# Hybrid decoder layer on 8 cores: products of own tokens taken unsplit in fp32, more weight slots, and the linear-attention output kept with channels on partitions

### What is the reference?

```python
h = rmsnorm(x)
xa, ga, q, fz, vi, og, gate_a, gate_b = split(h @ w_in)          # w_in 1024 x 8192
ya = rg_lru(causal_dwconv(xa, 4 taps)) * gelu(ga)                # recurrence over all tokens
ob = hgrn2(q, fz, vi)                                            # 8 heads of 128, state over all tokens
yb = rmsnorm_per_head(ob) * g * silu(og)
mix = sigmoid(gate_a) * (ya @ w_branch_a) + sigmoid(gate_b) * (yb @ w_branch_b)
x = x + rmsnorm(mix @ w_out)
up = causal_dwconv(rmsnorm(x) @ w_up, 3 taps)                    # w_up 1024 x 5632
x = x + rmsnorm((gelu(up_gate) * up_val) @ w_down)               # w_down 2816 x 1024
```

### What was edited?

1. Only the tiles of v and of the heads (12 tiles) are still split. All others go to TensorE as they landed, in fp32, with an fp32 activation (`h_own`, `ya`, `yb`, `mix_f`, `g_f`).
2. Two tiles of one row half (column groups 0 and 1) are multiplied together: an own round with the 64 own tokens gives columns 0 to 511 on rows 0 to 63 and columns 512 to 1023 on rows 64 to 127; a halo round has four groups of 32 rows, each with 32 tokens (the two halo tokens and 30 whose results there are not needed) and 256 columns. Norms over such a result add up row halves by a small matmul.
3. The ring has 6 slots from the start, and grows to 14 as memory of the splits and of the heads comes free.
4. The output o of a head is made with channels on partitions; its mean square comes from a matmul with ones, and `yb` needs no transposes.

```diff
-RING, MORE_RING = 4, 8
-PARTS = 3
-SLOTS = [["ga0"], ["q1"], ["ga1"], ["v1"], ["og0", "gA0"], ["og1", "gA1"], ["gB0", "gB1"], []]
+RING = 6
+PARTS = 2
+SLOTS = [["gaa", "gab"], ["oga"], ["ogb"], ["v1"], ["gAa", "gAb"], ["gBa"], ["gBb"], []]
+SPLIT = [n for n, name in enumerate(TILES) if name[0] in "vP"]
+JOIN = ["zb1a", "za0b", "za1b", "zb0b", "zb1b", "out0a", "out1a", "out0b"]
...
+                elif slot in (R_PART0, R_PART0_TOO):
+                    sp.wait_ge(tile_done, TILE[f"P{HEADS - 2}"] + 1)
+                elif slot in (R_PART1, R_PART1_TOO, R_H, R_H_TOO):
+                    sp.wait_ge(tile_done, LAST_P + 1)
+                elif slot in (R_LRU, R_LRU_TOO):
+                    sp.wait_ge(gates_done, 2 * HEADS)
...
-            def half_tile(psum, n, xh, xl, k0, first, last):
-                hi_landed(n)
-                for k in range(KT):
-                    over_hi(psum, n, xh(k0 + k), xl(k0 + k), k, first and k == 0)
-                lo_landed(n)
-                for k in range(KT):
-                    ins = over_lo(psum, n, xh(k0 + k), k, last and k == KT - 1)
-                return ins.then_inc(tile_done, 1)
+            def own_rounds(tiles, x, k0, acc, first, last, blocks=range(KT)):
+                for k in blocks:
+                    for c in range(2):
+                        ins = MM(acc[OWN * c:OWN * c + OWN, :], x[:, k0 + k, HALO:M],
+                                 w_raw[RAW_SLOT[tiles[c]]][:, HALF * k:HALF * k + HALF],
+                                 start=first and k == 0, stop=last and k == KT - 1, skip_group_check=True)
+                return ins
+            def halo_rounds(tiles, x, k0, acc, first, last, blocks=range(KT)):
+                for k in blocks:
+                    for q in range(4):
+                        c = HALF * k + QUART * (q % 2)
+                        ins = MM(acc[Q * q:Q * q + Q, :], x[:, k0 + k, 0:Q],
+                                 w_raw[RAW_SLOT[tiles[q // 2]]][:, c:c + QUART],
+                                 start=first and k == 0, stop=last and k == KT - 1, skip_group_check=True)
+                return ins
...
-                MM(o_p, att[0:M, :], v_own[0:M, P * j:P * j + P], start=True, stop=False)
-                MM(o_p, q_pre[:, :], s_0[:, :], start=False, stop=True).then_inc(o_done, 1)
+                MM(o_p, v_own[0:M, P * j:P * j + P], att[0:M, :], start=True, stop=False)
+                MM(o_p, s_0[:, :], q_pre[:, :], start=False, stop=True).then_inc(o_done, 1)
...
+                MM(o_sum, ones[:, :], o_sq[:, :], start=True, stop=True).then_inc(o_summed, 1)
```

More of the change, by code:

```diff
@@ L39, with pair, up_pair @@
 LAST = PRE - (NT - 1) * P
-COLS = 64
 HALF = D // 2
+QUART = D // 4
 KT = 4
 WT = KT * HALF
-RING, MORE_RING = 4, 8
-PARTS = 3
-SLOTS = [["ga0"], ["q1"], ["ga1"], ["v1"], ["og0", "gA0"], ["og1", "gA1"], ["gB0", "gB1"], []]
+Q = 32
+RING = 6
+PARTS = 2
+SLOTS = [["gaa", "gab"], ["oga"], ["ogb"], ["v1"], ["gAa", "gAb"], ["gBa"], ["gBb"], []]
 N_UPG = 2 * FF // HALF
[L51 to L56, removed]
+PAIRS = N_UPG // 2
+def pair(half):
+    return [f"{half[:-1]}{c}{half[-1]}" for c in range(2)]
+def up_pair(p, h):
+    return [f"up{2 * p + c}{h}" for c in range(2)]
+TILES = ["v0a", "v0b"] + pair("qa") + pair("qb")
+for _j, _fill in enumerate(SLOTS):
+    TILES += [f"P{_j}"]
+    for _f in _fill:
+        TILES += ["v1a", "v1b"] if _f == "v1" else pair(_f)
+for _f in ("zaa", "zba", "zab", "zbb", "outa", "outb"):
+    TILES += pair(_f)
+for _p in range(PAIRS):
+    TILES += up_pair(_p, "a") + up_pair(_p, "b")
+TILES += [f"up{N_UPG - 1}a", f"up{N_UPG - 1}b"]
 TILES += [f"down{g}" for g in range(N_UPG)]
@@ L59, with n_split @@
 N_TILES = len(TILES)
+SPLIT = [n for n, name in enumerate(TILES) if name[0] in "vP"]
+def n_split(n):
+    return sum(m < n for m in SPLIT)
 HPC = 11
@@ L73, with slots, arrivals @@
 GELU_S = 0.7978845608028654
[L76 to L81, removed]
-    return of
[L85 to L93, removed]
-def before(of, n):
-    return max((m for m in range(n) if of[m] == of[n]), default=-1)
+def slots(few, tiles, new_at):
+    turn, of, made = list(range(few)), {}, few
+    for n in tiles:
+        if n in new_at:
+            turn.append(made)
+            made += 1
+        else:
+            turn.append(turn.pop(0))
+        of[n] = turn[-1]
+    return of
+JOIN = ["zb1a", "za0b", "za1b", "zb0b", "zb1b", "out0a", "out1a", "out0b"]
+R_PART0, R_PART0_TOO, R_PART1, R_PART1_TOO, R_H, R_H_TOO, R_LRU, R_LRU_TOO = range(RING, RING + len(JOIN))
+MORE_RING = RING + len(JOIN)
+RAW_SLOT = slots(RING, range(N_TILES), [TILE[n] for n in JOIN])
+PART_SLOT = slots(PARTS, SPLIT, [])
+def before(of, n):
+    return max((m for m in of if m < n and of[m] == of[n]), default=-1)
+def arrivals(n):
+    return 16 * sum(RAW_SLOT[m] == RAW_SLOT[n] for m in range(n + 1))
+READS = [f"v0.{t}" for t in range(NT)] + ["q", "q~", "qT0", "qT1", "ga", "ga~", "gaT0", "gaT1",
+         "og", "og~", "ogT0", "ogT1"] + [f"v1.{t}" for t in range(NT)] + ["gA", "gA~", "gB", "gB~"]
+READ = {n: i + 1 for i, n in enumerate(READS)}
+TURNS = ["q", "ga", "og"]
 def layer(nc, x, mask_in, wts, par, lru, gains, out):
@@ L136, in layer @@
         w_raw = [new(f"w_raw{s}", [P, WT]) for s in range(RING)]
[L137 to L141, removed]
+        off_part = top[0]
+        w_hi, w_lo = [], []
+        for s in range(PARTS):
+            w_hi.append(new(f"w_hi{s}", [P, WT], F32R))
+            w_lo.append(new(f"w_lo{s}", [P, WT], F32R))
+        off_lru = top[0]
         lru_hi = new("lru_hi", [P, HEADS, 2, P], F32R)
@@ L233, in layer @@
         l_h = l_2
-        ya_t = new("ya_t", [P, M])
+        early, _ = over(off_l)
+        g_row = early("g_row", [1, D])
+        ones_row = early("ones_row", [1, P])
+        sp_t = early("sp_t", [P, 8, HEADS])
         assert top[0] <= nc.sbuf_usable_end, (top[0], nc.sbuf_usable_end)
[L237 to L249, removed]
-        assert tail_end[0] <= top[0]
+        tail, tail_end = over(off_t)
+        mix_t = tail("mix_t", [P, HALF + QUART])
+        mix_b = tail("mix_b", [P, HALF + QUART])
+        mix_f = tail("mix_f", [P, KD, M])
+        o_gg = tail("o_gg", [P, HALF + QUART])
+        h2 = tail("h2", [P, HALF + QUART])
+        junk_t = tail("junk_t", [P, HALF + QUART])
+        assert tail_end[0] <= top[0]
+        for s in range(2 * PARTS):
+            w_raw.append(at(f"w_raw{R_PART0 + s}", [P, WT], F32, off_part + WT * 4 * s))
+        for s in range(2):
+            w_raw.append(at(f"w_raw{R_H + s}", [P, WT], F32, off_h + WT * 4 * (2 + s)))
+        for s in range(2):
+            w_raw.append(at(f"w_raw{R_LRU + s}", [P, WT], F32, off_lru + WT * 4 * s))
         bank = [ctx.enter_context(nc.psum_tensor(f"bank{b}", [P, T], F32)) for b in range(8)]
-        B_FZ, B_XA, B_OWN, B_KT, B_S, B_R, B_I = 0, 1, 2, 4, 5, 6, 7
+        B_FZ, B_XA, B_OWN, B_HALO, B_KT, B_S, B_R, B_I = range(8)
         B_TURN = [0, 4, 0, 4]
@@ L397, in hcol @@
             return hc[:, j, c:c + 1]
[L400 to L422, removed]
+        ALL_CONSTS = 11
+        LAST_P = TILE[f"P{HEADS - 1}"]
         @block.sync
@@ L646, in gates, with evacuate_turned @@
+            def evacuate_turned(w, dst):
+                act.wait_ge(turned, TURNS.index(w) + 1)
+                for c in range(2):
+                    A(dst[:, KT * c:KT * c + KT, :].rearrange("p a b -> p (a b)"), bank[B_OWN + c][:, 0:KT * M], ACT.Copy)\
+                        .then_inc(own_read, 1)
             def gates(j):
@@ L866, in _ @@
+            act.wait_ge(x1_rs, 2)
+            for p in range(PAIRS + 1):
+                up_out(p)
+                first_tap(2 * p)
+                if p < PAIRS:
+                    first_tap(2 * p + 1)
+                gelu(2 * p)
+                if p < PAIRS:
+                    gelu(2 * p + 1)
             nc.scalar.preload_act_table_set(SET_EXP)
             act.wait_ge(down_done, 1)
-            A(junk_t[:, 0:HALF], bank[0][:, :], ACT.Square, accum_out=col(ssq, 0)).then_inc(d_squared, 1)
@@ L1097, in yb_low @@
[L1097 to L1103 removed]
+                four = slice(KT * b, KT * b + KT)
+                dve.wait_ge(o_exp, b + 1)
@@ new lines, in tiles_of, with landed, own_product @@
+            def tiles_of(w, h):
+                return [TILE[m] for m in pair(w + h)]
+            def landed(tiles):
+                for n in tiles:
+                    raw_landed(n)
+            def own_product(w, h, prior, between=None):
+                tiles, k0 = tiles_of(w, h), KT * (h == "b")
+                landed(tiles)
+                if h == "a":
+                    pe.wait_ge(own_read, READ[prior[0]])
+                own_rounds(tiles, h_own, k0, bank[B_OWN], h == "a", h == "b")
@@ L1357, in v_product @@
+            def v_product(g, prior, after=None):
+                tiles = [TILE[f"v{g}a"], TILE[f"v{g}b"]]
+                for t in range(NT):
+                    psum = bank[B_OWN + t % 2][:, :]
+                    if t >= 2:
```

(132 more changed lines are left out.)

870 lines of the change are left out of this document (338 added, 532 removed).

### What does the profiler show before the change?

One profiled execution on the slowest core, in us unless ns is written; L12 is line 12 of the kernel. 1 busy time (PEld: TensorE's weight loads), 2 busy tenths in 40 slices (PEclk: granted clock), 3 DMA queues, 4 the chain that ended last, 5 costly groups with the idle time before them and its releaser, 6 DMA issues.

```text
span 386.4 us, 4769 instructions; the slowest of 8 cores (380.6 to 386.4 us)
## 1 busy us (share of the span) xinstructions
PE 365.6 (95%) x1706; PEld 250.9 (65%) x1706; DVE 305.6 (79%) x447; ACT 245.2 (63%) x318; POOL 45.2 (12%) x78
## 2 busy tenths in 40 slices
PE   7999999999999999999999989977999999989994
PEld 4988686867778888768668667633665655545331
DVE  0665987769897805898888988999999999999721
ACT  3465653778775508778777949764567897867311
POOL 1010002040505000501404103110000000000000
PEclk9999999999999999999999999996999999999998
DMA  7993385423536110539259566868499999998961
GB/s 214 322 361 123 123 298 180 165 122 109 219 109 220 60 48 19 215 109 345 91 217 329 173 198 255 327 204 346 142 322 345 349 365 348 354 330 301 303 262 27
DMA packets 13382, 86.46 MB, mean 224 GB/s; under 512 B 1496, under 2 KB 2152, under 8 KB 3375
## 3 DMA queue, kind: packets, MB, share of 16 engines
q1 hardware_dynamic: 12649, 85.63, 63.2%
q10 hardware_dynamic: 710, 0.53, 0.5%
HBM read 85.36 MB, written 0.26 MB: 222 GB/s over the span
## 4 chain that ended last, share of the span: by engine, by line
DVE 48%; PE 37%; issue 7%; ACT 7%; ACTq 1%; POOL 0%; DVEq 0%; POOLq 0%
DVE w_lo L881 24%; PE bank L1318 6%; PE bank L1578 5%; PE bank L1313 5%; PE bank L1314 5%; DVE xc L1016 3%; DVE u_c L1237 3%; ACT w_hi L553 3%; PE bank L1388 3%; PE bank L1392 3%; PE bank L1389 3%; PE bank L1296 3%; DVE l L1040 2%; DVE f_t L996 1%; DVE pq L996 1%
## 5 line engine op out<-in xcount | busy, mean ns | idle before, releaser
L881 DVE TENSOR_TENSOR w_lo<-w_raw,w_hi 128x2048 fp32r<-128x2048 f32 x66 | 149.1, 2282 | 12.6 <-ACT w_hi L553 12.5
L553 ACT ACTIVATE w_hi<-w_raw 128x2048 fp32r<-128x2048 f32 x63 | 118.8, 1908 | 1.3 <-PE bank L1318 1.2
L1313 PE MATMUL bank<-w_hi,h_hi 128*66 128x512 f32 (+1 forms) x144 | 57.8, 401 | 0.0
L1314 PE MATMUL bank<-w_hi,h_lo 128*66 128x512 f32 (+1 forms) x144 | 56.6, 393 | 0.0
L1388 PE MATMUL bank<-h_hi,w_hi 128*128 128x512 f32 x128 | 51.4, 401 | 0.0
L1389 PE MATMUL bank<-h_lo,w_hi 128*128 128x512 f32 x128 | 50.4, 394 | 0.0
L1318 PE MATMUL bank<-w_lo,h_hi 128*66 128x512 f32 (+1 forms) x144 | 39.4, 395 | 1.8 <-DVE w_lo L881 1.8
L1313 PE MATMUL bank<-w_hi,g_hi 128*66 128x512 f32 x88 | 34.8, 396 | 0.3 <-issue 0.3
L1314 PE MATMUL bank<-w_hi,g_lo 128*66 128x512 f32 x88 | 34.6, 393 | 0.0
L1392 PE MATMUL bank<-h_hi,w_lo 128*128 128x512 f32 x128 | 32.4, 395 | 0.0
L1318 PEld LDWEIGHTS bank<-w_lo,h_hi 128*66 128x66 f32 (+1 forms) x144 | 22.6, 159 | 13.4 <-DVE w_lo L881 3.8
(11 more groups left out here) (190 smaller groups left out, 552.7 us busy)
## 6 DMA issues: line engine op xcount, KB each, us to landing
w_raw<-weights_dram SPq DMA_DIRECT2D x77, 1024.0 KB, 7.1
x_in<-x_dram SPq DMA_DIRECT2D x4, 512.0 KB, 11.3
lru_w<-lru_w_dram SPq DMA_DIRECT2D x1, 1024.0 KB, 19.5
v_own<-v_tm ACTq DMA_DIRECT2D x2, 132.0 KB
x<-x_dram SPq DMA_DIRECT2D x1, 264.0 KB
g_post<-gains_dram SPq DMA_DIRECT2D x1, 264.0 KB
g_pref<-gains_dram SPq DMA_DIRECT2D x1, 264.0 KB
valid<-there_dram SPq DMA_DIRECT2D x1, 256.0 KB, 19.5
```

What stands on the lines that cost most here:

```text
L553: A(w_hi[PART_SLOT[n]][:, :], w_raw[RAW_SLOT[n]][:, :], ACT.Copy).then_inc(hi_ready, 1)
L881: V.tensor_tensor(w_lo[PART_SLOT[n]][:, :], w_raw[RAW_SLOT[n]][:, :], w_hi[PART_SLOT[n]][:, :].bitcast(F32), ALU.subtract).then_inc(lo_rea ...
L1313: MM(psum, xh, part_of(w_hi, n, k), start=first, stop=False)
L1314: return MM(psum, xl, part_of(w_hi, n, k), start=False, stop=False)
```

### What were the times without the change?

| | |
|---|---|
| time, median of 3 | 387.36 us (387.16 to 388.36) |
| the profiled execution's own time | 388.14 us |
| its span, slowest core | 386.4 us |
| PE busy, PE weight load busy | 365.6 us (95%), 250.9 us (65%) |
| DVE busy | 305.6 us (79%) |
| ACT busy | 245.2 us (63%) |
| moved by DMA | 86.46 MB, mean 224 GB/s |
| weight tiles | 77 issues of 1024.0 KB, median 7.1 us from issue to landing |
| chain that ended last | DVE 48%, PE 37%, issue 7%, ACT 7% |

### What was expected?

TensorE bounds the heads, then the weight queue: heads end at about 210 us, 40 tiles take 120, gains and the second copy of x 3, last matmuls, norm and store 9, giving 342 us, range 325 to 358.

### Did it help?

Slower: a run takes 2.7% more time than it did.

The changed kernel takes 398.89 us (median of 4) beside 387.70 us for the kernel before on the same chip: 1.027 times the time, 95% interval 1.024 to 1.029. One of its four executions took 423.11 us with cores 4 to 7 at a lower granted clock (0.86 to 0.92), and the ratio is that of the other three. The kernel was to become 45 us faster and became 11 us slower. The profiled execution took 397.99 us, its slowest core (6) a span of 396.3 us, beside 386.4 us before.

The account below looks back on a forecast made before the run.

Parts of the forecast that it names:

- the saving on TensorE: Products of tile pairs: 2.5 us less per pair, 25 us less of TensorE over ten pairs before the last head's end.
- the cost of a pair of tiles on TensorE: Own and halo products of two unsplit tiles: about 3.1 us per pair, where two tiles cost 5.6 us.
- the own round of a pair: Product of a tile pair with the own tokens: 8 matmuls at 0.217 us, 1.7 us.
- the halo round: Product of a pair with the halo tokens: 16 half-column matmuls in four groups, 0.9 us to 1.7 with no gain from four.
- Heads: Stretch up to the last head's end: about 210 us instead of 239.3, by less TensorE work and no split waits.
- No waits for splits in heads 4 to 6.: Heads 4 to 6: TensorE no longer waits for splits, counted within the heads' end at about 210 us.
- The queue behind the heads: After the last head: weights set the time, 40 tiles at 350 GB/s, 3.0 us each, 120 us; TensorE's saving mostly becomes waiting.
- the way to slower: Halo groups do not overlap, pair 5.2 us; half clock in up and down products; about 430 us; chance of slower 3%.

### Why was the prediction wrong?

The forecast was 342 us, and the kernel took 398.89 us for 387.70 us before. Two things made this: the saving on TensorE that the forecast rested on did not exist, and TensorE now waits for splits in heads 0 and 3. The heads are measured here by the key transposes of the last one, at 239.3 us of the span before and 256.0 us now.

**The step that failed: the cost of a pair of tiles on TensorE.** It was predicted at about 3.1 us where two tiles had cost 5.6 us. The price came from the down product of the kernel before, 88 matmuls in 19.1 us, 0.217 us each. Those 88 rows of the trace are 44 matmuls of the program: in fp32 each is two instructions, and a pair of column halves on 64 rows each takes 0.89 us, not 0.43. So the own round of a pair (the 64 own tokens) took 3.58 us instead of 1.7, the halo round (the two tokens ahead of them) 1.86 us for 0.9 to 1.7, and the pair 5.45 us beside 5.56 us before. In passes of 512 columns (0.23 us): split, a row block of two tiles had been 2 x 3 = 6; now the own round is 4 and the halo round 2. The Trainium skill, FP8 and Floating Point Precision, section "TensorE Precision Notes", has fp32 as four passes through the array; the trace agrees, since two halves side by side need 0.89 us, four times 0.22. What the unsplit form saves by putting two halves side by side, it pays back in the halo round.

**Heads.** The last head was to end at 210 us for 239. With pairs at the old price it could not: the ten pairs before it kept TensorE busy for as long. With half of these ten products left out, so that a pair costs 2.7 us, and ScalarE's split of the next head's tile moved behind the sigmoid in the first two heads, the last key transposes came at 221 us. That is 26 us ahead of a kernel with the split moved alone, and the kernel took 0.944 of the time before on the same chip. That is the size of gain that the mis-sized term had promised; the reasoning from TensorE to the end was sound, the term was not.

**"No waits for splits in heads 4 to 6."** This was counted as a gain of some 4 us. The changed kernel indeed has no such wait there, but the kernel before had waited only 1.8 us for low parts in all its heads, and the twelve splits that are left now hold up more than that: in head 0 ScalarE, in order, waits for a tile that has not landed while the sigmoid that TensorE needs stands behind it (2 to 6 us idle in head 0), and in head 3 the second v tile is split behind the whole convolution (4.3 us idle, then up to 6 us at half clock). **These waits are the main cause of the slowdown:** with the splits of heads 0 and 1 and that of the second v tile moved, and nothing else, the kernel took 390.96 us beside 402.55 us unchanged and 390.33 us for the kernel before, on one chip. The 11.6 us are nearly all of the 12.2 us lost. On the four cores of that chip whose clock was 0.97 to 1.00, the slowest took 384.4 us with the splits moved, 396.8 us unchanged and 387.4 us in the kernel before. The prediction did not look at the order of work on ScalarE at all.

**The queue behind the heads.** The forecast had the weights set this stretch, and TensorE's saving there given to waiting. That was right in kind at full clock: with 14 slots the queue's share was 0.99 to 1.01 from 265 to 375 us, and with half of the 16 pairs behind the heads left out, 44 us of TensorE's work, the stretch was 140.7 us for 140.4. On a core with a clock of 0.89 behind the heads, on another chip, it was 145.6 us; there TensorE itself set the end, and did not wait for weights in the down product. The size was off by 8 us: 132 us predicted from the last head to the end of the span, 140.3 us measured, as the queue moved 325 to 343 GB/s instead of 350. Compared with the kernel before the stretch is shorter by 6.8 us, which is what the change did win. How much of that comes from the added slots, and how much from the splits taken off VectorE, which had been busy for 20.0 of 20 us there, was not separated.

**Together.** The prediction had 210 + 132 = 342 us; the profile has 256.0 + 140.3 = 396.3 us. Of the 54 us, 24 are TensorE's saving that was not there (ten pairs, 5.45 for 3.1 us), some 12 the waits for splits with the low clock behind them (the median over eight cores of what moving them gave), 8 the queue; some 10 stay unassigned, among them what had been taken off for waits in heads 4 to 6 and was hardly there. In the way to slower that the prediction named, with 5.2 us for a pair and 430 us in all, the four groups of the halo round were not to overlap and the clock to halve in the up and down products. Neither came: 32 instructions of 256 columns in 1.86 us, each 0.38 us long, do overlap, and the clock was 1.00 from 265 to 375 us and 0.90 in the 22 us behind. That its 5.2 us lie near the 5.45 us measured is luck.

### What carries over to other kernels?

Before a row of the profile serves as a unit price, its count is to be set against the count of operations in the program: 88 rows for 44 fp32 matmuls halved the price here and made a gain of 45 us out of a change that had none. In the heads, where TensorE was the bound, work taken off the two other engines was worth only what TensorE saved, here 0.1 us per pair. And where an engine works in order, a step that waits for a transfer belongs behind what others need from that engine now; each of the two waits of TensorE here, of 4 to 6 us, cost its length and then 3 to 6 us at half clock. The last stretch started when the heads set slots free, so that what was lost ahead of it was lost at the end: 12 us gained in the heads were 12 us of the span.

### What did the runs show of the hardware?

Matmuls on 64 and on 32 rows of the result overlap: two at once for 512 columns (16 instructions in 3.58 us, each lasting 0.59 us), four at once for 256 columns (32 instructions in 1.86 us, each lasting 0.38 us). With all groups running side by side, 512 columns on two groups of 64 rows take 0.895 us and 256 columns on four groups of 32 rows 0.465 us, so that the price per column streamed is about the same in both forms. The Trainium skill, TensorE: Matmul & The Clock Gate, Part 3, describes such packing of small matmuls by column groups, and the trace agrees.

TensorE came back from 4.3 us without work at 0.50 of its clock for about 6 us, with some 70 us of nearly full load ahead of the wait. On core 5 of the chip where both ran, the kernel without these waits kept 1.00 from 50 to 240 us, and the unchanged copy had a mean of 0.98.

With a lower clock the stretch behind the heads changed its bound: at 1.00 TensorE stood idle for 5.7 us before the down matmuls, waiting for weights, and they took 26.4 us; at 0.89 it had no such wait and they took 21.1 us, with whole weight tiles in both.
